# Group norm of an eight-core RWKV kernel: variance with tokens on partitions, root on GpSimd, spread back by TensorE

**Trace summary.** How to read it: one execution, slowest core, us unless ns; L and a number is a source line. 1 busy time by engine, 2 the same in 40 slices (tenths; PEclk the granted TensorE clock), 3 DMA queues, 4 the chain that set the end, 5 groups by cost and what they waited for, 6 DMA issues and landing times.

```text
span 2244.1 us, 60516 instructions; the slowest of 8 cores (2221.9 to 2244.1 us)
## 1 busy us (share of the span) xinstructions
PE 1843.9 (82%) x24395; PEld 1118.4 (50%) x24395; DVE 1206.4 (54%) x3006; ACT 1357.3 (60%) x3463; POOL 885.4 (39%) x1755
## 2 busy tenths in 40 slices
PE   2887778778998986799888888788888898779986
PEld 1465445665554563455444454454544556445554
DVE  2554566344557565365465465554556655554544
ACT  2455666676666674666555656666656567556662
POOL 1442344444445532444344432343344343344431
PEclk9998999779999998899898888998989999999998
DMA  8358445995545557455453628534634445644463
GB/s 169 58 93 164 70 72 105 142 147 91 95 87 95 93 90 150 60 94 82 73 95 60 128 56 158 85 72 76 113 68 77 100 85 96 102 91 83 77 105 102
DMA packets 100044, 216.41 MB, mean 96 GB/s; under 512 B 43161, under 2 KB 45362, under 8 KB 99734
## 3 DMA queue, kind: packets, MB, share of 16 engines
q0 software_dynamic: 50336, 168.05, 45.9%
q1 hardware_dynamic: 49430, 44.49, 7.9%
HBM read 364.69 MB, written 15.86 MB: 170 GB/s over the span
## 4 chain that ended last, share of the span: by engine, by line
PE 54%; ACT 14%; DVE 13%; issue 10%; POOL 5%; DMA 4%; DVEq 0%; SPq 0%; ACTq 0%; POOLq 0%
PE ps L192 41%; PE ps L195 9%; PE ps L198 4%; DVE s_dense L218 3%; ACT s_XZY L204 2%; ACT L201 2%; ACT s_R L201 2%; ACT s_dense L201 2%; DVE s_M L218 1%; DVE s_Mst L218 1%; DVE s_xt L218 1%; ACT s_xnb L201 1%; DMA mv<-s_dense 1%; POOL s_yM L215 1%; DVE s_R L224 1%
## 5 line engine op out<-in xcount | busy, mean ns | idle before, releaser
L192 PE MATMUL ps<-s_xnT,s_ring 128*128 128x256 bf16 (+1 forms) x4384 | 924.2, 349 | 49.4 <-DVE s_dense L218 25.6
L192 PEld LDWEIGHTS ps<-s_xnT,s_ring 128*128 128x128 bf16 x4384 | 396.7, 102 | 265.5 <-issue 64.3
L204 ACT CAST s_XZY<-ps 128x384 bf16<-128x384 f32 (+3 forms) x960 | 334.0, 393 | 155.9 <-PE ps L192 154.4
L234 POOL DMA_DIRECT2D s_ring<-wall x288 | 166.8, 580 | 553.6 <-PE ps L192 541.8
L195 PE MATMUL ps<-s_XZY 64*64 64x128 bf16 (+1 forms) x2624 | 199.4, 219 | 58.6 <-POOL s_XZY L215 29.4
L201 ACT ACT_TABLE_LOAD x147 | 188.6, 1283 | 80.1 <-PE ps L192 52.1
L195 PEld LDWEIGHTS ps<-s_XZY 64*64 64x64 bf16 x2624 | 141.8, 110 | 172.9 <-ACT s_XZY L204 78.2
L218 DVE SCALAR_TENSOR_TENSOR s_dense<-s_dense,ps 128x512 f32<-128x512 f32 (+1 forms) x168 | 109.8, 654 | 185.0 <-ACT s_dense L201 117.5
L201 ACT ACTIVATE s_dense<-ps 128x512 f32<-128x512 f32 (+3 forms) x208 | 117.1, 569 | 122.0 <-PE ps L192 107.7
L195 PE MATMUL ps<-s_XZY,s_i64b 64*64 64x64 bf16 x2624 | 183.1, 194 | 0.0
L192 PE MATMUL ps<-s_XZY 64*64 64x64 bf16 x2080 | 154.8, 196 | 0.0
(11 more groups left out here) (264 smaller groups left out, 4334.5 us busy)
## 6 DMA issues: line engine op xcount, KB each, us to landing
s_ring<-wall POOLq DMA_DIRECT2D x288, 512.0 KB, 6.4
s_xt<-xall SPq DMA_DIRECT2D x34, 512.0 KB, 9.1
y<-s_xt SPq DMA_DIRECT2D x17, 512.0 KB, 4.0
s_R<-ck POOLq DMA_DIRECT2D x16, 512.0 KB, 8.6
s_R<-cv POOLq DMA_DIRECT2D x8, 512.0 KB, 10.3
s_dense<-cv POOLq DMA_DIRECT2D x8, 512.0 KB, 10.9
s_dense<-rdd SPq DMA_DIRECT2D x16, 256.0 KB, 6.9
s_R<-swkv SPq DMA_DIRECT2D x16, 256.0 KB, 6.2
```

The source lines that it names most:

```text
L192: return self.put(self.e.matmul(out, lhsT, rhs, start=start, stop=stop))
L204: return self.put(self.e.copy(out=out, in_=in_))
L234: return self.e.dma_start(out=out, in_=in_)
```

**Old kernel.**

| | before |
|---|---|
| median of 3 runs | 2255.09 us (2245.09 to 2313.74) |
| profiled execution | 2245.22 us, its slowest core's span 2244.1 us |
| spans of the 8 cores | 2221.9 to 2244.1 us |
| granted TensorE clock of the cores | 0.924 to 0.932 |
| TensorE matmuls busy | 1843.9 us (82%) |
| TensorE weight loads | 1118.4 us (50%) |
| ScalarE | 1357.3 us (60%) |
| VectorE | 1206.4 us (54%) |
| GpSimd | 885.4 us (39%) |

**Reference program.**

```python
def _rwkv7(p, prev_row, wkv_state, mu, w0, ..., ln_g, ln_b):
    ...
    s_final, o = lax.scan(_wkv_step, wkv_state.astype(jnp.float32), seq)
    o = jnp.moveaxis(o, 0, 1)
    mean = jnp.mean(o, axis=-1, keepdims=True)
    var = jnp.mean(jnp.square(o - mean), axis=-1, keepdims=True)
    o = ((o - mean) * lax.rsqrt(var + GN_EPS) * ln_g.reshape(RWKV_HEADS, RWKV_HEAD)
         + ln_b.reshape(RWKV_HEADS, RWKV_HEAD))
    o = o + jnp.sum(r * k * r_k, axis=-1, keepdims=True) * v
    return o.reshape(b, t, D_RWKV), p[:, -1], s_final
```

**Modification.** Before, TensorE multiplied the squares `o2` by a block of ones, which left each head's sum of squares on all of its 64 channels (128 partitions by 256 tokens); ScalarE copied that out of PSUM into `m2` and took the root by Ln and Exp over all 256 columns. After, the squares are the stationary operand and two columns of the ones matrix are moved, which leaves the sums with tokens on partitions, in four columns. VectorE scales them and adds epsilon, GpSimd raises them to the power -0.5 and splits the result into two bf16 parts, and TensorE spreads each column over 64 channels by eight matmuls (two parts, two heads, two groups of 128 tokens) whose stationary operand is that column broadcast and whose moving operand is the identity. VectorE reads the result from PSUM bank 4 (bank 6 ahead of a sample unit). The two last steps of `post` on VectorE and the one on GpSimd are planned earlier in the round, and the head of a unit waits until the product two units back has been read.

```diff
@@ -1030,6 +1030,8 @@
         if g >= 1:
             E.wait_ge(S["dve_sc"], (g - 1, "end"))
             E.wait_ge(S["act_sc"], (g - 1, "wt", 1))
+        if g >= 2:
+            E.wait_ge(S["dve_po"], (g - 2, "d"))
         T0 = S0[:, :].bitcast(BF16)
         for G in range(nG):
             for q, src in enumerate((AR[:, 0, :], BT, KTt, VT)):
@@ -1086,7 +1088,7 @@
         if not u.sample:
             E.wait_ge(S["act_sc"], (g, "lv"))
             if g >= 1:
-                E.wait_ge(S["act_po"], (g - 1, "m2"))
+                E.wait_ge(S["dve_po"], (g - 1, "vr"))
             of_values(u, 0)
         yield stage_at(NK) + 0.5
         if not u.sample:
@@ -1203,11 +1206,28 @@
         yield stage_at(3) + 0.96
         E.wait_ge(S["act_po"], (g, "o2"))
         E.wait_ge(S["act_po"], (g, "ot"))
-        mm(O[:, 256:256 + n], K.blkb[:], K.o2[:, 0:n]).then_inc(S["pe_po"].up((g, "var")), 1)
+        for G in range(n // 128):
+            ins = mm(O[:, 256 + 2 * G:258 + 2 * G], K.o2[:, G * 128:G * 128 + 128], K.blkb[:, 0:65:64])
+        ins.then_inc(S["pe_po"].up((g, "var")), 1)
+        yield chain_at(1) + 1.28
+        nxt = K.units.get(g + 1)
+        if nxt is not None and nxt.sample:
+            E.wait_ge(S["dve_sc"], (g + 1, "u", 1))
+            B = ps[6]
+        else:
+            E.wait_ge(S["act_sc"], (g + 1 if nxt is not None else g, "wt", 0))
+            B = ps[4]
+        E.wait_ge(S["pool_po"], (g, "rh"))
+        E.wait_ge(S["pool_po"], (g, "rl"))
+        for G in range(n // 128):
+            for part, r in enumerate((K.rh, K.rl)):
+                for h in range(2):
+                    ins = E.mm_open(B[HS(h), G * 128:G * 128 + 128], r[:, 2 * G + h:2 * G + h + 1].to_broadcast([128, 64]), K.identb[:], part == 0, part == 1)
+        ins.then_inc(S["pe_po"].up((g, "bc")), 1)
 
     def final():
         yield T_FIN + 18.5
-        E.wait_ge(S["act_po"], (NU - 1, "m2"))
+        E.wait_ge(S["dve_po"], (NU - 1, "d"))
         E.wait_ge(S["dve_sc"], (NU - 1, "end"))
         E.wait_ge(S["act_pr"], (NU - 1, "raw"))
         E.wait_ge(S["act_lora"], ("raw", NP - 1))
@@ -1551,17 +1571,6 @@
             E.wait_ge(S["dve_po"], (g - 2, "e"))
             E.wait_ge(S["pool_po"], (g - 2, "y"))
         cpa(K.ot[g % 2][:, N], O[:, N]).then_inc(up((g, "ot")), 1)
-        yield 8.7
-        E.wait_ge(S["pe_po"], (g, "var"))
-        if g >= 1:
-            E.wait_ge(S["dve_po"], (g - 1, "d"))
-        cpa(K.m2[:, N], O[:, 256:256 + n]).then_inc(up((g, "m2")), 1)
-        yield 12.52
-        E.wait_ge(S["act_po"], (g, "m2"))
-        act(K.m2[:, N], K.m2[:, N], AF.Ln, bias=GN_EPS, scale=1.0 / 64).then_inc(up((g, "ln")), 1)
-        yield 13.02
-        E.wait_ge(S["act_po"], (g, "ln"))
-        act(K.m2[:, N], K.m2[:, N], AF.Exp, scale=-0.5).then_inc(up((g, "rs")), 1)
 
     def scan(u):
         g, par, j, nG, NK = u.g, u.par, u.j, u.n // 128, 3 if u.sample else 6
@@ -1929,6 +1938,7 @@
         E.mset(K.mcar[:], 0.0)
         E.mset(K.lnhalf[:], float(np.log(0.5)))
         E.mset(K.twob[:], 2.0)
+        E.mset(K.mhalf[:], -0.5)
         E.mset(K.ucarry[:], 0.0)
         for q_, off_ in enumerate((V_W0, V_A0, V_LNG, V_LNB)):
             ts(K.hv[:, 8 * q_:8 * q_ + 8], K.vecs[:, off_:off_ + 8], 0.5, ALU.mult)
@@ -2095,11 +2105,17 @@
         g, n, j = u.g, u.n, u.j
         N = slice(0, n)
         up = S["dve_po"].up
-        yield 16.35 if g in LAST else 22.33
-        E.wait_ge(S["act_po"], (g, "rs"))
+        yield stage_at(3) + 1.45
+        E.wait_ge(S["pe_po"], (g, "var"))
+        if g >= 1:
+            E.wait_ge(S["pool_po"], (g - 1, "rs"))
+        ts(K.vr[:, 0:n // 64], ps[7][:, 256:256 + n // 64], 1.0 / 64, ALU.mult, GN_EPS, ALU.add).then_inc(up((g, "vr")), 1)
+        yield 16.35 if g in LAST else 18.6
+        B = ps[6] if g + 1 < NU and K.units[g + 1].sample else ps[4]
+        E.wait_ge(S["pe_po"], (g, "bc"))
         E.wait_ge(S["act_po"], (g, "ot"))
-        stt(K.ot[g % 2][:, N], K.ot[g % 2][:, N], K.hv[:, 16 + j:17 + j], K.m2[:, N], ALU.mult, ALU.mult).then_inc(up((g, "d")), 1)
-        yield 17.52 if g in LAST else 22.34
+        stt(K.ot[g % 2][:, N], K.ot[g % 2][:, N], K.hv[:, 16 + j:17 + j], B[:, N], ALU.mult, ALU.mult).then_inc(up((g, "d")), 1)
+        yield 17.52 if g in LAST else 18.62
         E.wait_ge(S["dve_po"], (g, "d"))
         E.wait_ge(S["dve_pr"], (g, "t8"))
         stt(K.ot[g % 2][:, N], K.ot[g % 2][:, N], K.hv[:, 24 + j:25 + j], K.v[g % 3][:, N], ALU.add, ALU.add).then_inc(up((g, "e")), 1)
@@ -2377,7 +2393,18 @@
         g, n, j = u.g, u.n, u.j
         N = slice(0, n)
         up = S["pool_po"].up
-        yield 17.9 if g in LAST else 22.9
+        yield stage_at(3) + 1.65
+        E.wait_ge(S["dve_po"], (g, "vr"))
+        if g >= 1:
+            E.wait_ge(S["pool_po"], (g - 1, "rl"))
+        tt(K.rs[:, 0:n // 64], K.vr[:, 0:n // 64], K.mhalf[:, 0:n // 64], ALU.pow).then_inc(up((g, "rs")), 1)
+        E.wait_ge(S["pool_po"], (g, "rs"))
+        if g >= 1:
+            E.wait_ge(S["pe_po"], (g - 1, "bc"))
+        cp(K.rh[:, 0:n // 64], K.rs[:, 0:n // 64]).then_inc(up((g, "rh")), 1)
+        E.wait_ge(S["pool_po"], (g, "rh"))
+        tt(K.rl[:, 0:n // 64], K.rs[:, 0:n // 64], K.rh[:, 0:n // 64], ALU.subtract).then_inc(up((g, "rl")), 1)
+        yield 17.9 if g in LAST else 19.0
         E.wait_ge(S["dve_po"], (g, "e"))
         E.wait_ge(S["dve_pr"], (g, "gs"))
         dst = K.yRS[:, j, :] if u.sample else K.yR[u.p % 2][:, j, 256 * u.blk:256 * u.blk + 256]
@@ -2656,7 +2683,9 @@
         K.ee = sb("ee", (128, 2, 2))
         K.EBs = sb("EBs", (128, NB, 9))
         f = lambda name: sb(name, (128, 256))
-        K.r, K.k, K.w, K.s, K.ta, K.m2, K.kf = (f(nm) for nm in ("r", "k", "w", "s", "ta", "m2", "kf"))
+        K.r, K.k, K.w, K.s, K.ta, K.kf = (f(nm) for nm in ("r", "k", "w", "s", "ta", "kf"))
+        K.vr, K.rs, K.mhalf = (sb(nm, (128, 4)) for nm in ("vr", "rs", "mhalf"))
+        K.rh, K.rl = (sb(nm, (128, 4), BF16) for nm in ("rh", "rl"))
         K.ot = [f(f"ot{q}") for q in range(2)]
         K.kp = K.w
         K.v = [f(f"v{q}") for q in range(3)]
```

**Forecast.** The prediction took TensorE to bound the kernel, with 54% of the chain that ended last. Its terms, -22 - 17 + 17 = -22 us against fast executions near 2250 us, gave 2228 us, range 2192 to 2265 us.

**After the run.** The edit cost 3.7% of the run time.

The changed kernel took 2332.02 us (median of 4 runs, 2324.96 to 2333.88). The ratio to the kernel before is 1.0367, with a 95% interval of 1.0345 to 1.0389: some 82 us slower, where 22 us faster was forecast. The time lies outside the forecast range of 2192 to 2265 us. Every ratio here compares fast runs alone: in the others the cores of one die or of both showed a lower granted clock and took longer.

A forecast was written before the change was run, and what follows sets the result against it.

The forecast's parts named there:

- no term for the head's wait: At a unit's head: no wait counted; VectorE's and GpSimd's small operations were expected several us before TensorE asks, without wait.
- The way to a slower kernel: Spreading matmuls in the state chain: TensorE waits for GpSimd's late power, 1 us in 72 rounds, 2300 us; slower by over 2%: 0.10.
- ScalarE's term: On ScalarE: about 180 us less busy time, saving 22 us for table loads and 17 us for copy, Ln and Exp.
- TensorE's term: On TensorE: eight spreading loads and matmuls a unit, 0.45 us each unit, 30 us busy, costing about 17 us of span.

**Why the prediction was wrong.**

**The main cause of the outcome** is a wait that the prediction did not see. After the change the spread root lies in PSUM bank 4 (bank 6 ahead of a sample unit), and these are banks into which the next head writes. So the head, where TensorE starts the transposes of a later unit, waits until VectorE has multiplied by the root, and that multiply was planned behind the last update of the state and behind the scan over the decay. Before, the transposes started 0.06 us after the state update; after, 1.30 us, as 0.69 us of scan and 0.48 us of multiply stand between. TensorE's idle time before the first transposes rose from 37.1 to 107.9 us. With the multiply planned a little earlier (16.4 instead of 18.6 of 20), and all else of the change kept, the kernel took 0.9951 of the time before instead of 1.0367. With the wait and the places alone put into the kernel before, root still on ScalarE, it took 1.0355; with the places alone, 0.9999. So the loss is the wait, neither the arithmetic nor the moved steps. The wait also stood earlier than it had to: the transposes do not write bank 4, and with the wait moved behind them, all else of the change kept, the kernel took 1.0084 (1.0002 to 1.0166), which gives back some 64 of the 94 us, give or take 19.

**Its size.** Scan and multiply have means of 754 and 477 ns after: 1.23 us on each of the 64 prompt units gives 79 us, near the 71 us more of idle time. Part of the 82 to 94 us is the clock. After some of the heads that had waited, TensorE's granted clock was 0.50 (1.2 GHz) while it was busy throughout, so that 52 matmuls took 5.52 us instead of 3.85; over the run the 2048 projection matmuls of 256 columns took 330.2 us of busy time instead of 301.5, 29 us more. With the multiply early they took 297.5 us and with the wait alone in the kernel before 325.8 us. On the slowest core the clock fell to 0.50 within 4 us behind 6 of 72 heads before, 19 after, 4 with the multiply early and 18 with the wait alone, and the time at 0.50 was 331, 430, 339 and 430 us. So these slow stretches come and go with the wait; 13 more heads at 1.67 us each would be an estimated 22 us. Why some heads bring them on and others not was not tried. The Trainium skill ("TensorE: Matmul & The Clock Gate", Part 1) says that idle time drops the array to 1.2 GHz and activity brings 2.4 GHz back; the two levels of 0.50 and 1.00 here agree. The two shares, idle and slow, are not additive in the span, since other waits shrink where TensorE is slower.

**The step that failed: no term for the head's wait.** The prediction said that VectorE and GpSimd get small four-column operations several us before TensorE asks for their results, and expected no wait. That was right for the operations named, 2.1 us idle ahead of the spreading matmuls in all. But the prediction followed the root only forward, to its users, and not to whoever needs its bank next. The diff says it in one line, the new wait at the unit's head, and the prediction left the line out of the sum, at nothing; it cost 80 to 94 us. The way to a slower kernel that the prediction named (2300 us) was also the wrong one: it had TensorE stand at the spreading matmuls in the state chain, behind GpSimd's weight loads, at 1 us a round. That 1 us a round is near the idle time measured is luck, as the place was another: TensorE stood at the head, for VectorE.

**ScalarE's term, a gain of 39 us (22 for table loads, 17 for the copy, Ln and Exp)**: right in direction, too large. 116 table loads went, not 70 to 80, and 217 us of busy time, not 180: 31 loads stayed where at most 75 were reckoned, as the row norms run their roots in groups, two or more between two loads, and not each with a pair of its own. Yet with the multiply early Ln, Exp and all the table loads put back cost about 21 us (0.93%, give or take 0.35%); only the copy of the sums out of PSUM was left away, so that its price is not shown by itself. The 1283 ns of a load is what the Trainium skill states too ("ScalarE activation tables: per-element evaluation and per-set limits", "What a function is on this engine"), with one load between functions of different sets; here 116 of them on an engine with long waits for TensorE were worth less than a fifth of their 149 us.

**TensorE's term, a cost of 17 us for the spreading**: right in direction, and 17 us lies within what was measured. Eight further spreading matmuls in each unit cost about 11 us (0.51%, give or take 0.3%, with the multiply early). The busy time under it was too small: the eight take 50 us in the run, 0.74 us for each full unit, where 30 us and 0.45 us were reckoned. With the multiply early and the wait no longer felt, the net of ScalarE's relief and TensorE's work is 11 us faster, near -21 + 11. The two prices are each from a ratio of another chip than that of the kernel with the multiply early, so this closing of the sum is rough. The sum's own terms gave half of the 22 us that were forecast, and the missing term was over four times the forecast gain, with the other sign.

**Left open**: the wait costs about 94 us in the changed kernel (0.9951 to 1.0367, give or take 8 us) and about 80 us in the kernel before (0.9999 to 1.0355, give or take 10 us). The difference is hardly clear of noise, and whether the relieved ScalarE has a part in it was not tried. The kernel before was not run with its own multiply at 16.4, so how much of the 11 us gained with the multiply early is owed to the place alone is open.

**What to carry to other kernels.**

When a result moves from SBUF into a PSUM bank, look up who writes that bank next and what the reader stands behind in its engine's order; a new wait in a diff is a term of the sum, priced by the durations between the last thing that the waiter needed before and the thing that it needs now. Where such a wait stands on the bounding engine, plan the read of the bank as soon as the data are there, ahead of work that nobody waits for, and put the wait directly ahead of the first instruction that writes the bank. Time taken from an engine with long idle times is worth a small part of itself: here a tenth.

**What the runs showed of the hardware that was not expected.**

A wait of 1.1 us on TensorE can be dear for a second time: at the head at 1000.76 us the granted clock was 1.00 for the transposes and 0.50 from 1002.1 to 1005.5 us, with TensorE busy since the wait had ended, and the 52 matmuls behind it took 1.67 us longer. At 1030.55 us the same work behind a similar wait ran at 1.00 in 3.85 us. GpSimd's power took 1052 ns for four columns and 731 ns for two, about 160 ns a column, where its subtraction took 199 and 195 ns: over 256 columns, as ScalarE's root ran before, a power at that rate would be an estimated 41 us, longer than a round of 31 us, so that by this estimate the power is usable only with tokens on partitions.
